# Gated delta rule: 32x32 diagonal blocks inverted by substitution on VectorE and GpSimd, the top two doubling levels kept on TensorE

**Profiler page.** The page is one execution under the profiler, slowest core; times in us unless marked ns, Lnnn a source line. Parts: engine busy times, 40 slices in busy tenths (PEclk is TensorE's granted clock), DMA queues, the critical chain, the costliest instruction groups (busy, mean ns, idle before and its releaser), DMA issues.

```text
span 2766.8 us, 36287 instructions
## 1 busy us (share of the span) xinstructions
PE 2467.8 (89%) x14830; PEld 2087.8 (75%) x14831; DVE 1039.1 (38%) x1561; ACT 855.0 (31%) x1152; POOL 446.0 (16%) x196
## 2 busy tenths in 40 slices
PE   6999886888877999998988999987998888998994
PEld 4776665777765799998976556667897887897883
DVE  1311264444473222214210234223334667734544
ACT  2211243111100411113122123123434666644544
POOL 0000001323300200002000000005322444432411
PEclk8999988999998999999999999978999999999997
DMA  6111105433310122211211100005555888765755
GB/s 274 47 61 61 48 14 202 164 138 138 124 37 31 37 86 77 77 58 53 72 73 46 60 1 1 0 0 228 185 185 208 320 308 314 281 245 196 275 183 168
DMA packets 63233, 351.12 MB, mean 127 GB/s; under 512 B 6032, under 2 KB 11408, under 8 KB 30448
## 3 DMA queue, kind: packets, MB, share of 16 engines
q1 hardware_dynamic: 59440, 335.97, 33.5%
q0 software_dynamic: 3648, 12.95, 1.2%
HBM read 316.75 MB, written 32.15 MB: 126 GB/s over the span
## 4 chain that ended last, share of the span: by engine, by line
PE 45%; issue 14%; POOL 7%; DVE 4%; ACT 2%; DMA 0%; POOLq 0%; DVEq 0%; ACTq 0%; SPq 0%
PE ps L486 43%; POOL wring_x L1657 5%; PE ps L623 1%; PE ps L841 1%; DVE tmp L1177 1%; POOL arena_x L1368 1%; POOL rows L1840 0%; ACT hT L614 0%; PE ps L1751 0%; ACT tmp L893 0%; PE ps L1699 0%; DVE att L863 0%; DVE tmp L1185 0%; DMA arena<-rows,att 0%; DMA rows<-tmp 0%
## 5 line engine op out<-in xcount | busy, mean ns | idle before, releaser
L486 PE MATMUL ps<-hT,wring 128*128 128x320 f32 x1472 | 407.5, 440 | 12.3 <-ACT hT L614 10.6
L486 PEld LDWEIGHTS ps<-hT,wring 128*128 128x128 f32 x1472 | 284.5, 194 | 135.4 <-issue 21.3
L1657 POOL TENSOR_TENSOR wring_x<-wring,arena_x 128x2048 fp32r<-128x2048 f32 (+1 forms) x60 | 276.4, 4614 | 497.0 <-ACT arena_x L1651 497.0
L486 PE MATMUL ps<-arena_x,hT_x 128*128 128x256 f32 x2464 | 328.1, 290 | 23.6 <-issue 23.6
L486 PEld LDWEIGHTS ps<-arena_x,hT_x 128*128 128x128 f32 x2464 | 310.4, 196 | 27.2 <-issue 25.0
L1651 ACT ACTIVATE arena_x<-wring 128x2048 fp32r<-128x2048 f32 x153 | 283.3, 1854 | 92.2 <-DMA wring<-in_w_mgu 91.2
L486 PE MATMUL ps<-arena_x 128*128 128x512 f32 (+2 forms) x1144 | 255.7, 378 | 28.9 <-DVE arena_x L1826 13.3
L486 PEld LDWEIGHTS ps<-arena_x 128*128 128x128 f32 x1144 | 206.0, 204 | 60.2 <-issue 25.3
L1657 DVE TENSOR_TENSOR wring_x<-wring,arena_x 128x2048 fp32r<-128x2048 f32 (+1 forms) x90 | 222.5, 2472 | 75.3 <-ACT arena_x L1651 75.2
L486 PE MATMUL ps<-arena 128*128 128x128 f32 (+3 forms) x680 | 178.5, 420 | 7.0 <-ACT arena L893 4.8
L486 PE MATMUL ps<-wring_x,hT_x 128*128 128x256 f32 x1120 | 152.0, 284 | 2.7 <-POOL wring_x L1657 2.5
(11 more groups left out here) (274 smaller groups left out, 2925.7 us busy)
## 6 DMA issues: line engine op xcount, KB each, us to landing
wring<-in_w_mgu SPq DMA_DIRECT2D x105, 1024.0 KB, 5.9
wring<-in_w_mod SPq DMA_DIRECT2D x48, 1024.0 KB, 4.9
wring<-in_w_mdn SPq DMA_DIRECT2D x30, 1024.0 KB, 5.0
wring<-in_w_gu SPq DMA_DIRECT2D x22, 1024.0 KB, 4.8
wring<-in_w_mdn SPq DMA_DIRECT2D x20, 768.0 KB, 4.8
wring<-in_w_ev SPq DMA_DIRECT2D x14, 1024.0 KB, 5.6
rows<-hT SPq DMA_DIRECT2D x1, 12288.0 KB, 33.4
wring<-in_w_dn SPq DMA_DIRECT2D x16, 704.0 KB, 4.2
```

The source lines that it names most:

```text
L486: return nc.tensor.matmul(out, lhsT, rhs, start=first, stop=last)
L1657: eng.tensor_tensor(wslot_x[s][:, 0:size], wslot[s][:, 0:size], whi[b % 6][:, 0:size].bitcast(F32), ALU.subtract).then_inc(ready, 1)
```

**Old kernel.**

| before | |
|---|---|
| time, median of 3 runs | 2770.16 us (2768.65 to 2778.23) |
| the profiled execution: time, span | 2768.76 us, 2766.8 us |
| TensorE matmul, weight load, busy in the span | 2467.8 us (89%), 2087.8 us (75%) |
| VectorE, ScalarE, GpSimd busy | 1039.1, 855.0, 446.0 us |
| stage of the five tiles (TensorE's first product of the stage to the last level's last subtraction) | 448.98 to 769.91 us |
| scan (to the last update of the state) | to 839.28 us |
| 440 to 840 us in stretches of 40 us: granted TensorE clock | 0.79 1.00 0.83 0.85 0.98 0.87 0.93 0.90 1.00 1.00 |
| the same stretches: TensorE matmul busy, us | 24.2 39.6 31.7 31.8 39.5 31.8 33.0 38.0 32.1 25.4 |
| the same stretches: DMA, GB/s | 310 216 132 132 133 132 158 106 66 1 |

**Reference program.**

```python
def gated_delta_chunked(q, k, v, g, beta, s0):
    ...
    g = jnp.cumsum(g, axis=-1)
    gdiff = g[..., :, None] - g[..., None, :]
    decay = jnp.where(incl, jnp.exp(jnp.where(incl, gdiff, 0.0)), 0.0)
    kb = k * beta[..., None]
    m = jnp.where(strict, jnp.einsum('bhncd,bhnsd->bhncs', kb, k) * decay, 0.0)
    a = m + jnp.eye(CHUNK, dtype=f32)
    rhs = jnp.concatenate([v * beta[..., None], kb * jnp.exp(g)[..., None]], axis=-1)
    sol = lax.linalg.triangular_solve(a, rhs, left_side=True, lower=True, unit_diagonal=True)
    u, w = sol[..., :dv], sol[..., dv:]
    a_intra = jnp.einsum('bhncd,bhnsd->bhncs', q, k) * decay

    def step(s, inp):
        q_i, k_i, u_i, w_i, g_i, a_i = inp
        v_new = u_i - jnp.einsum('bhcd,bhde->bhce', w_i, s)
        o = (jnp.einsum('bhcd,bhde->bhce', q_i * jnp.exp(g_i)[..., None], s)
             + jnp.einsum('bhcs,bhse->bhce', a_i, v_new))
        ...
        s = s * jnp.exp(g_last)[..., None, None] + jnp.einsum('bhcd,bhce->bhde', k_dec, v_new)
        return s, o
```

**Patch.** Levels 0 to 4 of the doubling are dropped. All five tiles are prepared first, and the matrices stay in `DTs`. The 32x32 diagonal blocks (5 tiles x 4 heads x 4 blocks, 80 for each direction) go through DRAM into a layout with one block on each of 80 partitions. There each block is inverted by forward substitution of 31 steps with two operations each, the one direction on VectorE and the other on GpSimd. The inverses go back through DRAM into a compact layout, and VectorE multiplies them by a mask into full 128x128 matrices (`widen`); TensorE transposes those (`turn`). Levels 5 and 6 then run as before. The modulation blocks 0 to 29 stand before the first `turn`, one for each tile and the other 25 in a row; blocks 30 to 39 stand in the scan, two to a step; their reads from PSUM move from VectorE to ScalarE. The load of the state and the setting up of the modulation's norms move behind.

```diff
 LEVELS = 7
+MOD_SCAN = 30
+B32 = 32
+NB = NT * H * (P // B32)
...
-        TRI = ["tok", "gram", "grow", ("mA", 0), ("mA", 1), ("mB", 0), ("mB", 1), "C0"]
-        for lv in range(1, LEVELS):
-            TRI += [("T1", lv, 0), ("T1", lv, 1), ("mA", lv + 1)]
-            for d in range(2):
-                TRI += [("XT", lv, d)] + [("X", lv, d)] * (lv < LEVELS - 1) + [("mB", lv + 1)] * (d == 0)
-        DL = len(TRI)
+        TRI = [x for t in range(NT) for x in (("grow", t), ("tok", t), ("gram", t), ("mA", t), ("mB", t))]
+        TRI += [("mA", NT)] + [x for b in range(NT + 1, MOD_SCAN) for x in (("mA", b), ("mB", b - 1))] + [("mB", MOD_SCAN - 1)]
+        TRI += [("turn", 0)]
+        for t in range(NT):
+            TRI += [("T1", t, 5, 0), ("T1", t, 5, 1)] + [(x, t, 5, d) for d in range(2) for x in ("XT", "X")]
+            TRI += [("T1", t, 6, 0), ("T1", t, 6, 1)] + [("turn", t + 1)] * (t < NT - 1) + [("XT", t, 6, 0), ("XT", t, 6, 1)]
+        STEP = []
+        for i in range(NT):
+            b = MOD_SCAN + 2 * i
+            STEP += [(i, 0), (i, 1), ("mA", b), (i, 2), ("mB", b), ("mA", b + 1), (i, 3), ("mB", b + 1), (i, 4)]
...
-                    if (stage, j) == ("mod2", WS - 1):
-                        sync.wait_ge(s_zero, 1)
-                        sync.dma_start(rows_dram[IT:(ITEMS + 1) * IT, :].rearrange("(m p) c -> p m c", p=P),
-                                       spread(Sst[0], 1, 2 * ITEMS)).then_inc(y_rows_out, 16)
+                    if stage == "mod2":
+                        carry(sync, j)
+
+        def carry(sync, j):
+
+            if j == WS - 1:
+                sync.wait_ge(s_zero, 1)
+                sync.dma_start(rows_dram[IT:(ITEMS + 1) * IT, :].rearrange("(m p) c -> p m c", p=P),
+                               spread(Sst[0], 1, 2 * ITEMS)).then_inc(y_rows_out, 16)
+            if WS - 1 <= j < 2 * WS - 1:
+                t = j - WS + 1
+                done(sync, "tri", prod("gram", t))
+                for d in range(2):
+                    for g in range(4):
+                        sync.dma_start(blocks_of(z_dram, d, t, g),
+                                       quad(DTs[:, t, :])[g * B32:(g + 1) * B32, d, :, g * B32:(g + 1) * B32]
+                                       ).then_inc(z_out, 16)
+            if j == 2 * WS - 2:
+                sync.wait_ge(z_out, 16 * 8 * NT)
+                for d in range(2):
+                    sync.dma_start(zin[d], z_dram[d, :, :]).then_inc(z_in, 16)
+            if j == X_BACK:
+                sync.wait_ge(x_ready[0], 1)
+                sync.dma_start(x_dram[0, :, :], xin[0]).then_inc(x_out[0], 16)
+                bring_back(sync, 0)
+
+        def bring_back(eng, d):
+
+            eng.wait_ge(x_out[d], 16)
+            for t in range(NT):
+                for g in range(4):
+                    eng.dma_start(compact(t)[g * B32:(g + 1) * B32, d, :, :], blocks_of(x_dram, d, t, g)
+                                  ).then_inc(xc_in[d], 16)
...
         def pool_delta(pool):
-            for t in range(NT):
-                if t == 0:
-                    pool.wait_ge(g_ready, 1)
-                    full(pool, "obn", H - 1)
-                    pool.wait_ge(cn_out, 8 + H)
-                else:
-                    full(pool, "tri", prod(t - 1, ("XT", LEVELS - 1, 1)))
+            st = Steps(pool, pool_step)
+            pool.wait_ge(g_ready, 1)
+            full(pool, "obn", H - 1)
+            pool.wait_ge(cn_out, 8 + H)
+            pool.wait_ge(kv_out, 32)
+
+            def rows_of(t):
                 for d in range(2):
                     last = nc.gpsimd.tensor_copy(quad(gb)[:, d, :, :], spread(g_[:, d, t, :], 2, P))
                 last.then_inc(gb_ready, 1)
-                done(pool, "tri", prod(t, "gram"))
-                for lv in range(LEVELS):
-                    if lv == 1:
-                        pool.wait_ge(dt_ready, t + 1)
-                        full(pool, "tri", prod(t, "C0"))
+
+            rows_of(0)
+            for i in range(1, 2 * 5):
+                st.then(nc.gpsimd.tensor_tensor(diag, diag, cst[:, C_LVL + i * P:C_LVL + (i + 1) * P], ALU.add))
+            nc.gpsimd.tensor_tensor(diag, diag, ident, ALU.add).then_inc(diag_ready, 1)
+            for t in range(NT):
+                if t + 1 < NT:
+                    full(pool, "tri", prod("grow", t))
+                    rows_of(t + 1)
+                pool.wait_ge(e_out, t + 1)
+                for d in range(2):
+                    nc.gpsimd.tensor_tensor(quad(DTs[:, t, :])[:, d, :, :], quad(dE[t % 2])[:, d, :, :],
+                                            spread(beta[:, d, t, :], 2, P), ALU.mult).then_inc(eb_ready, 1)
+            pool.wait_ge(z_in, 32)
+            pool.wait_ge(x_init, 1)
+            substitute(nc.gpsimd, st, 1)
+            pool.dma_start(x_dram[1, :, :], xin[1]).then_inc(x_out[1], 16)
+            bring_back(pool, 1)
+            pool.wait_ge(x_ready[0], 1)
+            pool.wait_ge(y_rows_out, 16)
+            for t in range(NT):
+                for n, lv in enumerate((5, 6)):
                     for d in range(2):
-                        if lv > 1:
-                            full(pool, "tri", prod(t, ("T1", lv - 1, d)))
+                        if t:
+                            full(pool, "tri", prod("T1", t - 1, lv, d))
                         mask = cst[:, C_LVL + (lv * 2 + d) * P:C_LVL + (lv * 2 + d + 1) * P]
-                        nc.gpsimd.tensor_tensor(quad(dC)[:, d, :, :], quad(dM)[:, d, :, :],
-                                                spread(mask, 1, H), ALU.mult).then_inc(c_ready, 1)
+                        nc.gpsimd.tensor_tensor(quad(dC[n])[:, d, :, :], quad(DTs[:, t, :])[:, d, :, :],
+                                                spread(mask, 1, H), ALU.mult).then_inc(cm_ready[n], 1)
+            pool.wait_ge(xt_ready, 2 * NT)
+            pool.dma_start(Sst[1], I["state"]).then_inc(state_in, 16)
+
+        def substitute(eng, st, d):
+
+            order = "p (r c) -> p r c" if d else "p (c r) -> p r c"
+            L, X = (ap.rearrange(order, r=B32) for ap in (zin[d], xin[d]))
+            for k in range(B32 - 1):
+                rest, n = B32 - 1 - k, k + 1
+                part = ztmp[d][:, 0:rest * n].rearrange("p (r c) -> p r c", r=rest)
+                st.then(eng.tensor_tensor(part, L[:, k + 1:B32, k:k + 1].broadcast_to([NB, rest, n]),
+                                          X[:, k:k + 1, 0:n].broadcast_to([NB, rest, n]), ALU.mult))
+                last = eng.tensor_tensor(X[:, k + 1:B32, 0:n], X[:, k + 1:B32, 0:n], part, ALU.subtract)
+                if k < B32 - 2:
+                    st.then(last)
+            last.then_inc(x_ready[d], 1)
+            eng.wait_ge(x_ready[d], 1)
...
+                pe_mod_a("tri", prod("mA", t), t)
+                pe_mod_b("tri", prod("mA", t), prod("mB", t), t)
+            pe_mod_a("tri", prod("mA", NT), NT)
+            for b in range(NT + 1, MOD_SCAN):
+                pe_mod_a("tri", prod("mA", b), b)
+                pe_mod_b("tri", prod("mA", b - 1), prod("mB", b - 1), b - 1)
+            pe_mod_b("tri", prod("mA", MOD_SCAN - 1), prod("mB", MOD_SCAN - 1), MOD_SCAN - 1)
+            pe_turn(0)
+            for t in range(NT):
+                XT = XTs[t % 2]
+                done(nc.tensor, "tri", prod("turn", t))
+                for n, lv in enumerate((5, 6)):
                     for d in range(2):
-                        nc.tensor.wait_ge(c_ready, 2 * (LEVELS * t + lv) + d + 1)
-                        done(nc.tensor, "tri", prod(t, "C0" if lv == 1 else ("X", lv - 1, d)))
-                        s = take("tri", prod(t, ("T1", lv, d)))
+                        nc.tensor.wait_ge(cm_ready[n], 2 * t + d + 1)
+                        if lv == 6:
+                            done(nc.tensor, "tri", prod("X", t, 5, d))
+                        s = take("tri", prod("T1", t, lv, d))
                         for out, r in zip(bank(s), heads_of(d)):
-                            last = mm(out, dC[:, r], dD[:, r], True, True)
+                            last = mm(out, dC[n][:, r], dD[:, r], True, True)
                         last.then_inc(ps_full[s], 1)
-                    pe_mod_a(t, lv + 1)
+                    if lv == 6 and t + 1 < NT:
+                        pe_turn(t + 1)
                     for d in range(2):
-                        done(nc.tensor, "tri", prod(t, ("T1", lv, d)))
-                        if lv > 1:
-                            done(nc.tensor, "tri", prod(t, ("XT", lv - 1, d)))
-                        s = take("tri", prod(t, ("XT", lv, d)))
+                        done(nc.tensor, "tri", prod("T1", t, lv, d))
+                        if lv == 6:
+                            done(nc.tensor, "tri", prod("XT", t, 5, d))
+                        s = take("tri", prod("XT", t, lv, d))
                         for out, r in zip(bank(s), heads_of(d)):
```

(194 more changed lines are left out.)

97 lines of the change are left out of this document (29 added, 68 removed).

**Forecast.** It took a tile-after-tile, level-after-level chain of TensorE and its partners as the bound. The stage falls from 321 to about 212 us, the scan grows 7 us: 102 us less, minus 12 us, gives 90 us; 2680 us, range 2650 to 2725.

**After the run.** The kernel now needs 3.6% less time.

| | before | after |
|---|---|---|
| time, median | 2774.19 us (2768.65 to 2783.46, 4 runs) | 2675.82 us (2671.98 to 2677.40, 4 runs) |
| ratio | | 0.964, 95% interval 0.9609 to 0.9672 |
| span of the profiled execution | 2766.8 us | 2672.9 us |
| stage of the five tiles | 321.2 us | 225.0 us |
| scan | 69.4 us | 73.0 us |

A forecast was written before the change was run, and what follows sets the result against it.

The forecast's parts named there:

- preparation of five tiles: Start of the stage: preparing all five tiles takes about 40 us, with the 12 MB write on the DMA engines for 33 us.
- blocks onto 80 partitions: After preparation: the 32x32 blocks arrive on their partitions at about 55 us into the stage, 15 us on.
- substitution: Serial passage: 62 operations, GpSimd slowest at 50 us (27 us elements, 23 us fixed cost and waits), ending at 105 us.
- from there to the first turn: After substitution: GpSimd issues 21 transfers in 30 us, then widening and the first turn take 4 us.
- turns and two levels, five tiles: End of the stage: 13 us a tile with the turn, without modulation, 65 us for five, plus 8 us for low clock.
- scan, more than before: Scan after the stage: takes ten modulation blocks into its gaps and grows by 7 us.
- The slower case that I named: DRAM passage: 10,240 pieces of 128 bytes and GpSimd's issues take over 100 us more; 2790 us; slower given 0.05.
- the one for VectorE: Substitution on VectorE: 0.14 us plus 1.04 ns an element, about 20 us, nearer 27 us with waits.
- GpSimd's 21 transfers: After substitution: GpSimd issues them in 30 us, to 135 us; 25 modulation blocks end at about 120 us, hidden.
- The term of 34 us: From substitution's end to the first turn: 30 us for GpSimd's transfers, 4 us for widening and turn.
- the slow start: Start of the two kept levels: 8 us added for TensorE's low clock.
- The 12 us that I took off for contention: Whole gain: 12 us deducted from 102 us for queues and contention between the two engines, leaving 90 us.

**Why the prediction was right, and which terms of it were not.**

The prediction said 2680 us in a range of 2650 to 2725 us, 90 us less than before; the kernel took 2675.82 us, 98 us less by the medians and 93.9 us less by the profiled spans. **The main cause is as forecast: four of the six levels after the first, and with them the modulation, leave a chain that every tile repeated.** Before, each of the five tiles took 64.0 us in that chain, and in its levels TensorE worked nearly without a gap (over the stretch from 480 to 760 us, preparation included, it was busy 88% of the time). After, a tile takes 12.4 us for the two kept levels and about 14 us for its preparation, and one serial passage of 90.5 us is paid once for all five. The stage went from 321.2 to 225.0 us. A part of the modulation moved by itself (ten blocks from the tiles into the scan, all levels kept) gave 17.9 us; so this part alone is not the cause of the 94 us. How the rest divides between the levels and the 25 blocks that now run beside the substitution was not separated. An estimate: a level with its block took 7.6 us and a block costs 1.8 us by that run, so four levels in five tiles weigh 4 x 5 x 5.8 = 116 us, and the 35 blocks that left the tiles 63 us; the passage takes 90.5 us of this back. By this estimate the levels alone would be worth 25 us net, and the rest needs the room that the passage and the scan give to the modulation; no run shows that division.

The passage was forecast term by term, and there the total came out well because errors cancelled, which is luck:

| part of the stage, us | forecast | measured |
|---|---|---|
| preparation of five tiles | 40 | 68.3 |
| blocks onto 80 partitions | 15 | 10.1 |
| substitution (forecast for GpSimd; measured on VectorE, on GpSimd 42.3) | 50 | 42.0 |
| from there to the first turn | 34 | 38.4 |
| turns and two levels, five tiles | 73 | 66.1 |
| stage | 212 | 225.0 |
| scan, more than before | 7 | 3.6 |

- **Preparation was mis-sized by 28 us, the largest error.** I had added up the work of the busiest engine and left out the order. VectorE formed the exponents of the next tile before it freed the PSUM buffer of this tile's Gram products. TensorE takes its buffers from a ring of four in a fixed order, so its next transposes waited 5.1 us per tile for that buffer, and VectorE in turn waited up to 9.3 us for TensorE. With only these two parts exchanged, the preparation of all five tiles took 44.9 us, near the forecast of 40 us, and the stage 204.6 us instead of 225.0 us. The kernel then took 2651.0 us, so some 20 us more were still to be had there.
- **The blocks' way through DRAM was cheap.** The slower case that I named, in which pieces of 128 bytes cost over 100 us, did not come. A transfer of 16 KB in such pieces landed in 1.8 us (median), and the way back cost SyncE 0.43 us an issue and GpSimd 0.54 us (7.62 us for 14). The Trainium skill, DMA: Bandwidth & Descriptors, section on issuing engines that are not separate DMA queues, says that issuing on several engines only saves the time on the sequencer; the trace fits this: the transfers of both queues landed in about 2 us, but the last four of GpSimd's, issued when the weight loads of the other queue had started again, in 6.3 us. With GpSimd's substitution left out, the write of VectorE's inverses met the weight loads and took 10.85 us instead of 2.72 us.
- **Substitution: the sum for GpSimd was 8 us too high, the one for VectorE was wrong.** I took 20 us, 27 with waits, for VectorE from long rows of before; it needed 42.0 us, and GpSimd, for which I took 50 us, 42.3 us. With GpSimd's substitution left out the same operations took 30.5 us; with the blocks laid in rows instead of columns, both engines at work, 37.9 us. So 11.5 us come from GpSimd at the same time, 4.1 us from the stride in its presence. The Trainium skill, VectorE: DVE Perf Modes, section on two Vector instructions with no wait between them, says that what VectorE reads as its second SBUF input goes through an interface shared with GpSimd; the 600 ns alone and 850 to 930 ns together fit this, without showing that this interface is the cause. Alone, VectorE's operations rise from 208 ns for 31 elements to 605 ns for 256, 1.76 ns an element. The Trainium skill, Vector Engine (DVE) Microarchitecture Reference, section on measured stream behaviour, gives 1.73 ns where one source hops 4 KiB at every element and 1.05 ns where all are adjacent. The product here, with one source repeated and one stepping 32 words, is near the first. The same table of the Trainium skill gives 2.5 ns where both sources, or the output alone, step 24 words, which the subtraction here, whose output steps 32 words, did not come to (600 ns for 256 elements).
- **The modulation blocks were not hidden.** I had GpSimd's 21 transfers end last, 30 us after the substitution, and the modulation end 15 us before them. In fact these transfers were back after 23 us, both directions were widened at 595.2 us, and TensorE was still at modulation blocks until 609.5 us. SyncE waits for the inverses in the queue of the weight loads, behind block 22, so the loads behind it stood still: TensorE was idle for 16.2 us. With the wait behind block 26 the way from the substitution to the first turn fell from 38.4 to 29.0 us and the kernel took 2667.3 us. A block took 2.8 us there at the lower clock, where one took 1.54 us before the clock fell (520.87 to 522.41 us); what that added to the way was not separated. The term of 34 us had nearly the right size for the wrong reason.
- **The kept levels and the scan were slightly over-estimated**: 12.4 us a tile against 13, about 4 us instead of 8 us for the slow start, and 3.6 us for ten blocks in the scan against 7.
- **The 12 us that I took off for contention** stand against the 13 us by which the stage missed the sum. They covered a different cost, so this match is luck as well.

**What to carry to other kernels.**

A chain that repeats per tile is best left by doing its common part once for all tiles, even if that part is slow for itself: one passage of 90 us with two round trips through DRAM cost less than four levels in each of five tiles (an estimated 116 us, without their modulation), and it left TensorE free for 25 modulation blocks. Price the stretches in front of and behind such a passage by following who frees which buffer for whom, not by the work of the busiest engine; two statements in another order were worth 20 us here. And never put a wait for a result into the queue that feeds another engine with weights, unless enough loads have been issued to last until the result is there.

**What the runs showed of the hardware.**

- VectorE is slower beside GpSimd when both do elementwise work on two SBUF tensors: 256 elements on 80 partitions took VectorE 600 ns alone and 850 to 930 ns beside GpSimd. GpSimd's pace depends on VectorE's too: when VectorE's stride was taken away, GpSimd's own operations went from 891 and 848 ns to 707 and 791 ns. GpSimd alone was not measured.
- Side by side on short operations the two engines took nearly the same time: 42.0 us on VectorE and 42.3 us on GpSimd for 62 operations each. For 512 elements of a masked copy GpSimd had needed 1272 ns before, VectorE about 688 ns for a subtraction.
- TensorE ran through most of the modulation blocks at the lower of its two clock levels, 1.2 GHz. Behind the idle 8.7 us that ended at 532.7 us, with modulation products alone to do, the 16 products of a block took 1.93 us instead of 1.07 us; the granted clock was 0.57 from 520 to 560 us, where TensorE was busy for 31.1 of the 40 us, and 0.50 from 560 to 600 us. It was 0.78 from 600 to 640 us, where the levels begin, and 0.96 from 640 to 680 us. A modulation block cost 2.8 us at the lower level.
- A small transfer can wait long behind weight loads of 1 MB: the 320 KB of inverses took 2.72 us to land in the changed kernel, where no bytes had moved for the 5 us before, and 10.85 us where the last weight load had been issued 0.4 us before.
